# Down projection of a transformer block: results stored from the y rows, residual buffers freed by VectorE, no barrier before it

**Profile.** One profiled execution on the slowest core, in us unless ns is written; L12 is line 12 of the kernel. 1 busy time (PEld: TensorE's weight loads), 2 busy tenths in 40 slices (PEclk: granted clock), 3 DMA queues, 4 the chain that ended last, 5 costly groups with the idle time before them and its releaser, 6 DMA issues.

```text
span 2014.2 us, 36519 instructions; the slowest of 8 cores (1996.9 to 2014.2 us)
## 1 busy us (share of the span) xinstructions
PE 1852.7 (92%) x13752; PEld 1323.5 (66%) x13752; DVE 793.3 (39%) x1118; ACT 770.6 (38%) x1252; POOL 96.4 (5%) x185
## 2 busy tenths in 40 slices
PE   1678999999998899989989999999999998999994
PEld 0335777777775667764458888888888884444441
DVE  3565144444446433325554444444444441101122
ACT  2444366666678555554652222222222220101110
POOL 0000000000000000000000000000000001000000
PEclk7788999999999999999999999999999999999997
DMA  9334211212002840004454445454544556744446
GB/s 203 123 100 67 43 22 23 43 23 43 12 12 41 129 66 8 8 26 129 138 127 86 74 75 79 69 84 69 80 74 74 82 88 127 109 79 74 76 125 186
DMA packets 41768, 155.81 MB, mean 77 GB/s; under 512 B 4600, under 2 KB 6008, under 8 KB 39160
## 3 DMA queue, kind: packets, MB, share of 16 engines
q0 software_dynamic: 28048, 97.00, 31.3%
q1 hardware_dynamic: 13552, 56.49, 9.5%
HBM read 233.69 MB, written 16.78 MB: 124 GB/s over the span
## 4 chain that ended last, share of the span: by engine, by line
PE 83%; DMA 7%; DVE 4%; ACT 3%; issue 3%; SPq 0%; ACTq 0%; DVEq 0%; POOLq 0%
PE psA L1367 15%; PE psB L1367 15%; PE psA L1482 6%; PE psB L1482 6%; PE psB L711 5%; PE psB L716 4%; DMA out<-xo 3%; PE psB L713 2%; PE psA L1164 2%; PE psA L1166 2%; DMA xa<-x_p 2%; PE psA L788 2%; PE psA L769 2%; PE psA L1003 2%; PE psB L1019 2%
## 5 line engine op out<-in xcount | busy, mean ns | idle before, releaser
L1367 PE MATMUL psA<-h2T,wu 128*128 128x258 bf16 x2752 | 309.7, 273 | 0.5 <-DVE Y L1402 0.5
L1367 PE MATMUL psB<-h2T,wu 128*128 128x258 bf16 x2752 | 309.7, 273 | 0.0
L1367 PEld LDWEIGHTS psA<-h2T,wu 128*128 128x128 bf16 x2752 | 269.2, 98 | 34.2 <-issue 0.8
L1367 PEld LDWEIGHTS psB<-h2T,wu 128*128 128x128 bf16 x2752 | 269.3, 98 | 33.5
L878 DVE TENSOR_TENSOR Am<-EZ,EC 128x516 bf16<-128x516 f32 x160 | 111.4, 696 | 208.3 <-ACT EC L842 208.1
L1378 ACT ACTIVATE A<-psB,gp_s 128x1032 f32<-128x1032 f32 x44 | 53.4, 1214 | 252.8 <-PE psB L1367 250.3
L1378 ACT ACTIVATE A<-psA,gp_s 128x1032 f32<-128x1032 f32 x44 | 53.3, 1212 | 213.2 <-PE psA L1367 209.6
L1045 ACT ACTIVATE Pm<-psA 128x516 bf16<-128x516 f32 x160 | 95.7, 598 | 92.6 <-PE psA L1006 48.2
L842 ACT ACTIVATE EC<-psA 128x516 f32<-128x516 f32 x160 | 96.0, 600 | 89.0 <-PE psA L788 88.9
L1394 DVE SCALAR_TENSOR_TENSOR A<-psB,gp_s,A 128x1024 f32<-128x1024 f32 x44 | 56.5, 1284 | 185.3 <-ACT A L1378 185.3
L1482 PE MATMUL psA<-wdp,G 128*128 128x512 bf16 x528 | 122.1, 385 | 5.9 <-DVEq L163 5.9
(11 more groups left out here) (241 smaller groups left out, 2808.0 us busy)
## 6 DMA issues: line engine op xcount, KB each, us to landing
wu<-wup_p POOLq DMA_DIRECT2D x88, 512.0 KB, 9.1
wdp<-wdn_p POOLq DMA_DIRECT2D x44, 512.0 KB, 6.3
xa<-x_p SPq DMA_DIRECT2D x32, 512.0 KB, 9.9
wo<-w_o POOLq DMA_DIRECT2D x4, 2048.0 KB, 18.8
xr<-x_own SPq DMA_DIRECT2D x8, 1024.0 KB, 9.3
x1s<-yv SPq DMA_DIRECT2D x8, 1024.0 KB, 6.2
xo<-x1s SPq DMA_DIRECT2D x16, 512.0 KB, 4.9
out<-xo SPq DMA_DIRECT2D x16, 512.0 KB, 5.8
```

Source lines behind the costliest of these rows:

```text
L1367: r = mm(PS(4 * hh + s, 0, CH), wu[i][hh][:, k, :], h2T[:, k, s, 0:CH], start=(k == 0), stop=(k == 15))
```

**Timings so far.**

| what | us |
|---|---|
| median of 3 runs (lowest, highest) | 2008.09 (2006.43, 2010.42) |
| the profiled execution's own time | 2015.21 |
| its span on the slowest core, core 7 | 2014.2 |
| spans of the eight cores | 1996.9 to 2014.2 |
| TensorE busy (share of the span) | 1852.7 (92%) |
| VectorE busy | 793.3 (39%) |
| ScalarE busy | 770.6 (38%) |

**Reference program.**

```python
h = rmsnorm(x, g_ffn_pre[l])
u = causal_depthwise_conv(h @ w_up[l], conv_w[l], conv_b[l])
gate, val = jnp.split(u, 2, axis=-1)
y = (jax.nn.gelu(gate, approximate=True) * val) @ w_down[l]
x = x + rmsnorm(y, g_ffn_post[l])
```

**Modification.** The barrier is taken out. SyncE and GpSimd wait for the last up matmul (s_um) or the last G tile (s_G) before they load into buffers that overlap the up projection's; TensorE starts the down projection with cc = 0 and 1 for blocks 0 to 3 (psA), then for blocks 4 to 7 (psB), each half after VectorE's last read of those banks. At the end, the residual's columns 0 to 1535 are loaded into one buffer xoA and the last 512 into one of three xoB, both by GpSimd; VectorE writes the first 1536 columns of the result in place into y and the last 512 into xoB, and SyncE stores them from there, in three stores per block.

```diff
@@ -1423,25 +1423,44 @@
 
     for cc in range(4):
         pool_load_wdp(0, cc)
-    barrier()
     AR.release("h2T", "A0_0", "A0_1", "A1_0", "A1_1", "Y_0", "Y_1", "Gg",
                "wu0_0", "wu0_1", "wu1_0", "wu1_1", "wu2_0", "wu2_1")
 
 
     wdp += [AR.alloc(f"wdp{i}", [128, 4, 512], BF16) for i in range(4, 11)]
-    xo = [AR.alloc("xo0", [128, 1024], F32, top=True)]
     y = [AR.alloc(f"y{tb}", [128, 1536], F32) for tb in range(8)]
     gfp_b = AR.alloc("gfp_b", [128, D], F32)
-    xo += [AR.alloc(f"xo{i}", [128, 1024], F32) for i in (1, 2)]
+    xoA = AR.alloc("xoA", [128, 1536], F32)
+    xoB = [AR.alloc(f"xoB{i}", [128, 512], F32) for i in range(3)]
+    yq = AR.alloc("yq", [128, 512], F32)
     junkF = AR.alloc("junkF", [128, 512], BF16, top=True)
     s_gfp = sem("gfp_loaded")
-    s_xo = [sem(f"xo_loaded{i}") for i in range(3)]
-    s_out = [sem(f"out_stored{i}") for i in range(3)]
-    s_half = sem("out_half_ready")
+    s_xoa = sem("residual_front_loaded")
+    s_xob = [sem(f"residual_back_loaded{i}") for i in range(3)]
+    s_outa = sem("out_front_stored")
+    s_outb = [sem(f"out_back_stored{i}") for i in range(3)]
+    s_front, s_back = sem("out_front_ready"), sem("out_back_ready")
 
     def f_pool():
-        for cc in range(4, 11):
+        def front(tb):
+            if tb > 0:
+                pool.wait_ge(s_front, 2 * tb)
+            pool.dma_start(out=xoA[:], in_=x1s_d.ap()[tb * 128:(tb + 1) * 128, 0:1536]).then_inc(s_xoa, 16)
+
+        def back(tb):
+            if tb >= 3:
+                pool.wait_ge(s_outb[tb % 3], 16 * (tb // 3))
+            pool.dma_start(out=xoB[tb % 3][:], in_=x1s_d.ap()[tb * 128:(tb + 1) * 128, 1536:2048]).then_inc(s_xob[tb % 3], 16)
+
+        pool.wait_ge(s_um, 8 * NCT)
+        for cc in range(4, 8):
             pool_load_wdp(0, cc)
+        pool.wait_ge(s_G, NCT)
+        for cc in range(8, 11):
+            pool_load_wdp(0, cc)
+        front(0)
+        for tb in range(3):
+            back(tb)
         for n in range(1, 4):
             for cc in range(11):
                 if cc < 10:
@@ -1449,41 +1468,47 @@
                 else:
                     pool.wait_ge(s_dm, 8 * n)
                 pool_load_wdp(n, cc)
+        for tb in range(1, 8):
+            front(tb)
+            if tb + 2 < 8:
+                back(tb + 2)
 
     def f_sp():
+        sp.wait_ge(s_um, 8 * NCT)
         sp.dma_start(out=gfp_b[:], in_=bass.AP(grow, 2 * D, [[0, 128], [1, D]])).then_inc(s_gfp, 16)
-
-        def load(i):
-            tb, half = i // 2, i % 2
-            if i >= 3:
-                sp.wait_ge(s_out[i % 3], 16 * (i // 3))
-            sp.dma_start(out=xo[i % 3][:], in_=x1s_d.ap()[tb * 128:(tb + 1) * 128, half * 1024:(half + 1) * 1024]).then_inc(s_xo[i % 3], 16)
-
+        for tb in range(8):
+            rows = out_d.ap()[tb * 128:(tb + 1) * 128, :]
+            sp.wait_ge(s_back, 2 * tb + 2)
+            sp.dma_start(out=rows[:, 1536:2048], in_=xoB[tb % 3][:]).then_inc(s_outb[tb % 3], 16)
+            for h in range(2):
+                sp.wait_ge(s_front, 2 * tb + h + 1)
+                sp.dma_start(out=rows[:, 768 * h:768 * h + 768], in_=y[tb][:, 768 * h:768 * h + 768]).then_inc(s_outa, 16)
+        sp.wait_ge(s_outa, 16 * 16)
         for i in range(3):
-            load(i)
-        for i in range(16):
-            tb, half = i // 2, i % 2
-            sp.wait_ge(s_half, i + 1)
-            sp.dma_start(out=out_d.ap()[tb * 128:(tb + 1) * 128, half * 1024:(half + 1) * 1024], in_=xo[i % 3][:]).then_inc(s_out[i % 3], 16)
-            if i + 3 < 16:
-                load(i + 3)
-        for i in range(3):
-            sp.wait_ge(s_out[i], 16 * len(range(i, 16, 3)))
+            sp.wait_ge(s_outb[i], 16 * len(range(i, 8, 3)))
 
     def f_pe():
+
+        first = [(cc, tb) for half in (range(4), range(4, 8)) for cc in range(2) for tb in half]
         for n in range(3):
-            for cc in range(11):
+            order = [(cc, tb) for cc in range(11) for tb in range(8)]
+            if n == 0:
+                order = first + order[16:]
+            for cc, tb in order:
                 pe.wait_ge(s_wdp[cc], 16 * (n + 1))
-                for tb in range(8):
-                    if cc == 0 and n > 0:
-                        pe.wait_ge(s_yev, 8 * (n - 1) + tb + 1)
-                    for q in range(4):
-                        c = 4 * cc + q
-                        r = mm(PS(tb, 0, 512), G[:, c, tb * 128:(tb + 1) * 128], wdp[cc][:, q, :], start=(c == 0), stop=(c == NCT - 1))
-                    if cc == 10:
-                        r.then_inc(s_dm, 1)
-                    elif tb == 7:
-                        r.then_inc(s_dpc, 1)
+                if n == 0 and cc == 0 and tb % 4 == 0:
+                    pe.wait_ge(s_t0, 2 * NCT - 1 + tb // 4)
+                if n == 0 and cc == 10 and tb == 0:
+                    pe.wait_ge(s_G, NCT)
+                if cc == 0 and n > 0:
+                    pe.wait_ge(s_yev, 8 * (n - 1) + tb + 1)
+                for q in range(4):
+                    c = 4 * cc + q
+                    r = mm(PS(tb, 0, 512), G[:, c, tb * 128:(tb + 1) * 128], wdp[cc][:, q, :], start=(c == 0), stop=(c == NCT - 1))
+                if cc == 10:
+                    r.then_inc(s_dm, 1)
+                elif tb == 7:
+                    r.then_inc(s_dpc, 1)
 
         for tb in range(8):
             pe.wait_ge(s_yev, 16 + tb + 1)
@@ -1518,20 +1543,18 @@
             dve.wait_ge(s_dq, 24 + tb + 1)
             dve.tensor_reduce(rs, ssF[:, 4 * tb:4 * tb + 4], mybir.AxisListType.X, ALU.add).then_inc(s_dss, 1)
             dve.wait_ge(s_dr, tb + 1)
-            i = 2 * tb
-            dve.wait_ge(s_xo[i % 3], 16 * (i // 3 + 1))
-            xh = xo[i % 3]
-            dve.scalar_tensor_tensor(xh[:], y[tb][:, 0:1024], rs, xh[:], ALU.mult, ALU.add).then_inc(s_half, 1)
-
-            dve.wait_ge(s_half, 2 * tb + 1)
-            yt = y[tb][:, 0:512]
-            dve.scalar_tensor_tensor(yt, PS(tb, 0, 512), rs, gfp_b[:, 1536:2048], ALU.mult, ALU.mult).then_inc(s_yt, 1)
-            i += 1
-            dve.wait_ge(s_xo[i % 3], 16 * (i // 3 + 1))
-            xh = xo[i % 3]
-            dve.scalar_tensor_tensor(xh[:, 0:512], y[tb][:, 1024:1536], rs, xh[:, 0:512], ALU.mult, ALU.add).then_inc(s_yt, 1)
-            dve.wait_ge(s_yt, 2 * tb + 2)
-            dve.tensor_tensor(xh[:, 512:1024], yt, xh[:, 512:1024], ALU.add).then_inc(s_half, 1)
+            xb = xoB[tb % 3]
+            yt = yq
+            if tb > 0:
+                dve.wait_ge(s_back, 2 * tb)
+            dve.scalar_tensor_tensor(yt[:], PS(tb, 0, 512), rs, gfp_b[:, 1536:2048], ALU.mult, ALU.mult).then_inc(s_back, 1)
+            dve.wait_ge(s_xob[tb % 3], 16 * (tb // 3 + 1))
+            dve.wait_ge(s_back, 2 * tb + 1)
+            dve.tensor_tensor(xb[:], yt[:], xb[:], ALU.add).then_inc(s_back, 1)
+            dve.wait_ge(s_xoa, 16 * (tb + 1))
+            for h in range(2):
+                yh = y[tb][:, 768 * h:768 * h + 768]
+                dve.scalar_tensor_tensor(yh, yh, rs, xoA[:, 768 * h:768 * h + 768], ALU.mult, ALU.add).then_inc(s_front, 1)
 
     f_pool()
     f_sp()
```

**After the run.** Change in run time: -1.0%.

The kernel became faster: the ratio of its time to the time before, on the same chip, is 0.9895, 95% interval 0.9881 to 0.9909, which is 21 us of 2007.96. The median of four executions is 1989.59 us; one of them was disturbed (a lower granted clock on one die, 2202 us) and is left out of the ratio, the others took 1984.0 to 1989.9 us. The forecast was 1982 us, 1977 to 1990.

The account below looks back on a forecast made before the run. TensorE was taken to set the pace until its last matmul, then the residual loads and stores. Turn 8.8 + tail 18 - lag 1 = 26 us gained, so 2008.1 becomes 1982 us, range 1977 to 1990.

Parts of the forecast that it names:

- the turn from up to down projection: Between last up and first down matmul: 5.9 us idle behind the barrier plus 2.9 us of slow matmuls, 8.8 us gained.
- 10 us behind the last matmul: Tail: square and statistics, last quarter, two front halves and last stores remain, 10 us instead of 28, gaining 18 us.
- 1 us of lag: Tail, single front buffer: 7 us load, 2.1 us of VectorE, round 9.3 us, just under TensorE's 9.5; 1 us allowed.
- The strongest way to slower: Tail: front load beside stores takes over 11 us, round 13.4, seven rounds give back 27 us, time 2012 us; slower 0.03.
- 8.8 + 17 in the forecast: Gain at the up-to-down turn, 8.8 us, and in the tail, 18 us less 1 us of front-buffer lag.

**Why the prediction was right, and where its sum was off.**

The measured gain of 21 us (0.9895 of the time before) has two causes. Without the barrier TensorE goes on working: with the barrier and the plain order of pieces put back alone, the kernel took 0.9941 of the time before, which is 9.2 us more. And the residual buffer no longer waits for a store: with its next load held until the block's front stores had landed, and nothing else undone, the kernel took 0.9948, which is 10.6 us more. The two make up 19.8 of the 21 us, each known to about 5 us by its interval; on the slowest cores of the profiles they are 8.7 us in TensorE's stretch and 10.2 behind the last matmul (24.5 against 14.3).

- The forecast put the turn from up to down projection at 8.8 us, 5.9 of idle time and 2.9 at the low clock. The two profiles show 8.9 (312.8 against 303.9 us from the last up to the last down matmul). The granted clock was 0.58 for 6 us after 5.9 us of idle TensorE and stays at 1.00 without the idle time; with the barrier put back it was 0.57. Right in mechanism and size.
- The forecast put 10 us behind the last matmul where there had been 28. Six of eight cores show 8.1 to 8.2: VectorE ends 5.3 us behind it, the last stores take 2.8. That the stores would take 4 us and the arithmetic 6 was a little too much.
- The forecast allowed 1 us of lag for the single front buffer, by a load of 7 us and a round of 9.3 us against TensorE's 9.5 per block. This step was wrong, by its own numbers first: halfway between 6.3 us for 512 KB and 9.3 for 1024 KB lies 7.8 and not 7, 7 and 2.1 make 9.1 and not 9.3, and with 7.8 the round is 9.9 us, already over 9.5. On the slowest core most loads took about 7.85 us and a round with one of them 10.44, since GpSimd's 0.53 us from VectorE's last read to the start of the load had no term in the sum either. The seven rounds came to 71.4 us against 66.5 for seven blocks, about 5 us too long; 1.2 us more came from ScalarE's table load of 1.28 us in the first block, which the cores without lag made up. Together that is the lag of about 6.2 us (14.3 against 8.1). With a second front buffer VectorE waits for no front load on any core, although loads there took up to 8.5 us (median of a core): the lag was the buffer's. Its price in time is not clear of the noise, 0.9874 of the time before with overlapping intervals. The metric takes the slowest core, so a lag on two cores of eight counts in full when one of them is the slowest.
- The strongest way to slower, a load of over 11 us, did not come; the medians are 5.4 to 7.8 us by core, and the longest load on the two lagging cores was 8.7. Its 2012 us were also a few too many: 27.3 given back of 26.8 gained make 2008.6.

Together: 8.9 + 13.7 us in the two profiles, against 8.8 + 17 in the forecast. Two errors of size partly cancelled, a tail about 2 us shorter than forecast and a lag about 5 us longer. The range held the median, 1989.59, by 0.4 us, and the runs were spread over 1984.0 to 1989.9; that it fell inside is in part luck.

What stays open is why loads were long on some cores. The last section has what the runs show.

**What to carry to other kernels.**

A buffer that is filled, read and refilled has a round: landing of the load, its reader, and all that stands between the reader's end and the next load's start. Compare that sum with the period of the engine that feeds the stage, here 10.4 us against 9.5, and take the load from the core where it is longest (7.8 us here, where another core had 5.4). If they are close, half a microsecond per round adds up, here to 3.3 us over seven rounds, and a second buffer in space that is already dead took the waits away. A store in such a round is worth taking out by writing the result somewhere that need not be refilled (10.6 us here). A barrier between two matmul stages cost its idle time and the low-clock matmuls that followed, 9 us here.

**What the runs showed of the hardware that was not expected.**

In some of these executions loads and stores are longer where neighbouring cores (0 and 1, 2 and 3 and so on by number) reach their tails at the same time. In the changed kernel cores 4 and 5 start the last four blocks (the psB matmuls of the last part) 1.3 us apart, cores 2 and 3 start them 4.3 us apart. The DMA issues of core 5 in the tail:

```profile
out<-y SPq DMA_DIRECT2D x16, 384.0 KB, 3.6
xoA<-x1s POOLq DMA_DIRECT2D x7, 768.0 KB, 7.8
out<-xoB SPq DMA_DIRECT2D x8, 256.0 KB, 5.5
```

Those of core 3:

```profile
out<-y SPq DMA_DIRECT2D x16, 384.0 KB, 2.5
xoA<-x1s POOLq DMA_DIRECT2D x7, 768.0 KB, 5.6
out<-xoB SPq DMA_DIRECT2D x8, 256.0 KB, 2.0
```

With the second front buffer, cores 0 and 1 were 0.5 us apart and took 5.3 and 6.1 us for the 384 KB store; cores 2 and 3 were 4.3 apart and took 2.6 and 2.5. With the barrier put back no two neighbours were less than 3.4 us apart, and no core lagged. In the kernel before, cores 6 and 7 and cores 0 and 1 were 0.1 to 0.2 us apart and ended 25.8 to 28.0 us behind their last matmul, while cores 2 to 5, with neighbours 4.7 to 5.5 us apart, ended 19.5 to 24.8 behind.

Two runs do not fit. With the buffer held until the front stores had landed, cores 0 and 1 were 0.1 us apart, and their loads took 5.8 and 6.3 us and their 384 KB stores 2.8 and 3.0, hardly more than on cores 4 and 5, 5.0 us apart (5.8 and 5.0, 2.9 and 3.4); a front load never runs beside the core's own front stores there. With the loads issued by SyncE, cores 2 and 3 were 5.5 us apart, and their 384 KB stores still took 5.7 and 4.9 us; there a load stands ahead of the last front store on SyncE's queue.

The HBM page of the Trainium skill (HBM Reference, "Specifications (TRN2)") says that the two cores of a domain share its bandwidth; cores 5 and 3 of the changed kernel agree with that in direction, and the two runs just named do not show it. A shortage of bandwidth as such is not shown: core 5 moved 188 GB/s on average in its tail (the last number of its window):

```profile
1907.40:1973.90 66.50, 66.50 (x309) 29.95 (x306) 22.61 (x33) 9.62 (x29) 5.86 (x11) 1.00 0.75 188
```

No run here changed the distance of two cores on purpose, and loads beside stores may be as much of the condition as the neighbour. So this is a relation that some runs show and not a cause that was tested.
